# Third attention of a two-model kernel: values, query blocks and half of the output product moved between the heads, and score sum and maximum joined

### What does this kernel compute?

```python
def shared_kv(h, kv_norm, w_kv):
    hn = rms_norm(h, kv_norm)
    k, v = jnp.split(hn @ w_kv, 2, axis=-1)
    k = rotary(k.reshape(B, S, H, dh), jnp.arange(S), ROPE_DIM, ROPE_THETA_2)
...
def moba_attention(x, w_q, w_o, kb, vb, k_mean):
    q = (x @ w_q).reshape(B, S, H, dh)
    q = rotary(q, jnp.arange(S), ROPE_DIM, ROPE_THETA_2) * (dh ** -0.5)
...
        s_own = jnp.einsum('bhqd,bhkd->bhqk', qi, k_own).astype(jnp.float32)
        s_own = jnp.where(k_pos[None, :] <= q_pos[:, None], s_own, neg_inf)
        p = jax.nn.softmax(jnp.concatenate([s_sel, s_own], axis=-1), axis=-1).astype(vb.dtype)
...
    return o @ w_o
...
            kb, vb, k_mean = shared_kv(h, kv_norm, w_kv)
            h = h + moba_attention(rms_norm(h, attn_norm[j]), w_q[j], w_o[j], kb, vb, k_mean)
        h = h + hier_moe(rms_norm(h, ffn_norm[layer]), ...)
```

### What was edited?

The heads become a loop of eleven steps, and other work of the stage is written into it. Only the first two value blocks and the first two query blocks still come before it. The other two value blocks stand in steps 0 and 1, query blocks 2 and 3 in steps 2 and 4, and the rotations of blocks 1, 2 and 3 in steps 0, 3 and 5. The output product is cut in two by its input chunks: four products over chunks 0 to 3 (`woa`) and four over chunks 4 to 7 (`wo`), each with one quarter of a weight tile and its own addition into the residual. The first two of `woa` stand in steps 8 and 9, the rest behind the heads. The split of the heads' outputs into high and low parts (`SPLIT2`) is laid between the heads too. On VectorE the scaled score plus mask (one instruction) and the two maxima (two instructions) become two instructions, each of which adds the mask, scales by a negative factor and reduces by a minimum; the exponential on ScalarE then takes scale -1. `mS` moves from the buffer `sq` to the arena. PSUM banks 0 to 3 serve the heads and 4 to 7 the rest. The diff leaves out bookkeeping of semaphore counts.

```diff
@@ -476,24 +476,75 @@
         if n >= 1:
             plan_next(("mkrot", n - 1), "dve")
     plan_next(("mkrot", 3), "dve")
-    for j in range(2):
-        for tt in range(2):
-            plan_next(("mv", j, tt), "act")
-    for n in range(4):
-        plan_columns("mq", n, "act", 2, n // 2, 2 * (n % 2))
-        if n >= 1:
-            plan_next(("mqrot", n - 1), "dve")
-    plan_next(("mqrot", 3), "dve")
-    for h in range(8 + 3):
-        if h < 8:
-            plan(("mscore", h), "dve", h % 2)
-        if 2 <= h < 10:
-            plan(("mturn", h - 2), "act", 2 + h % 2)
-        if h >= 3:
-            plan(("mpv", h - 3), "act", 4 + h % 2)
-    turn[0] = 6
-    for n in range(4):
-        plan_columns("wo", n, "dve", 2, n // 2, 2 * (n % 2))
+
+    HEADS2 = 8
+    FILL2 = {0: ("mv", 1, 0), 1: ("mv", 1, 1), 2: ("mq", 2), 4: ("mq", 3), 8: ("woa", 0), 9: ("woa", 1)}
+    ROT2 = {0: 1, 3: 2, 5: 3}
+    SPLIT2 = {5: (0,), 6: (1,), 7: (2, 3), 8: (4,), 9: (5,), 10: (6,)}
+
+    def plan_block_stage():
+
+        act = [("mv", 0, 0), ("mv", 0, 1), ("mq", 0), ("mq", 1)]
+        dve = [("mqrot", 0)]
+        for s in range(HEADS2 + 3):
+            if s < HEADS2:
+                dve.append(("mscore", s))
+            if s in ROT2:
+                dve.append(("mqrot", ROT2[s]))
+            if s in FILL2:
+                (dve if FILL2[s][0] == "woa" else act).append(FILL2[s])
+            if 2 <= s < HEADS2 + 2:
+                act.append(("mturn", s - 2))
+            if s >= 3:
+                act.append(("mpv", s - 3))
+        dve += [("woa", 2), ("woa", 3)] + [("wo", n) for n in range(4)]
...
+        for key in (("mv", 0, 0), ("mv", 0, 1), ("mq", 0), ("mq", 1)):
+            fill(key)
+        put(("mqrot", 0))
+        for s in range(HEADS2 + 3):
+            if s < HEADS2:
+                put(("mscore", s), s % 2)
+            if s in ROT2:
+                put(("mqrot", ROT2[s]))
+            if s in FILL2:
+                fill(FILL2[s])
+            if 2 <= s < HEADS2 + 2:
+                put(("mturn", s - 2), 2)
+            if s >= 3:
+                put(("mpv", s - 3), 3)
+        for key in [("woa", 2), ("woa", 3)] + [("wo", n) for n in range(4)]:
+            fill(key)
+
+    plan_block_stage()
     plan_moe(1)
     plan_norm(10)
 
@@ -665,9 +716,9 @@
     mv = area(2 * D, 2, D)
     mropes = area(2 * REAL, 2, REAL)
     mtmp = area(2 * 512, 2, 512)
-    mS = sq[:, :, :].rearrange("p a b -> p (a b)")[:, 0:3 * 384].rearrange("p (u w) -> p u w", u=3)
     mpT = area(2 * 384, 2, 384)
     mrot = area(2 * REAL, 2, REAL)
+    mS = area(3 * 384, 3, 384)
 
     pos[0] = 0
...
@@ -1546,41 +1597,70 @@
                 turned("mk", n - 1, mtmp[:, (n - 1) % 2, :])
         turned("mk", 3, mtmp[:, 1, :])
         pe.wait_ge(xn_ready, xn_base[7] + 8)
-        for j in range(2):
-            w = weights(("kv", 2 + j))
-            for tt in range(2):
-                rows(("mv", j, tt), w, 0, 512, xn, META + tt * P, META + (tt + 1) * P)
-        for n in range(4):
-            columns(("mq", n), xhr, xlr, REAL, "xq" if n == 0 else None)
-            if n >= 1:
-                turned("mq", n - 1, mtmp[:, (n - 1) % 2, :])
-        turned("mq", 3, mtmp[:, 1, :])
-        pe.wait_ge(rope_done, 6 + 8)
-        got(("mv", 1, 1))
-        for h in range(8 + 3):
-            if h < 8:
-                o = take(("mscore", h))
-                pe.matmul(o[:, 0:P], mq[:, h, 0:P], mk[:, h, 0:P], start=True, stop=True)
-                pe.matmul(o[:, P:384], mq[:, h, P:REAL], mk[:, h, :], start=True, stop=True).then_inc(psum_full, 1)
-            if 2 <= h < 10:
-                g = h - 2
+
+        def values2(j, tt):
+            rows(("mv", j, tt), weights(("kv", 2 + j)), 0, 512, xn, META + tt * P, META + (tt + 1) * P)
+
+        def half_product2(key, chunks):
+
+            o = take(key)
+            c0 = uses[key]["quarter"]
+            pe.wait_ge(wl_ready, c0 + 1)
+            for k in chunks:
+                pe.wait_ge(xl_ready, split_base["moba"] + k + 1)
+                for c in range(2):
+                    w = slice(2 * P * (k % 4) + P * c, 2 * P * (k % 4) + P * c + P)
+                    out_ = o[:, c * REAL:(c + 1) * REAL]
+                    pe.matmul(out_, wl[:, c0 % 4, w], xhr[:, k, :], start=(k == chunks[0] and c == 0), stop=False,
+                              skip_group_check=True)
+                    pe.matmul(out_, wh[:, c0 % 4, w], xlr[:, k, :], start=False, stop=False, skip_group_check=True)
+                    mm = pe.matmul(out_, wh[:, c0 % 4, w], xhr[:, k, :], start=False, stop=(k == chunks[-1]),
+                                   skip_group_check=True)
+            mm.then_inc(psum_full, 1)
+
+        for tt in range(2):
+            values2(0, tt)
+        columns(("mq", 0), xhr, xlr, REAL, "xq")
+        columns(("mq", 1), xhr, xlr, REAL)
+        turned("mq", 0, mtmp[:, 0, :])
+        for s in range(HEADS2 + 3):
+            if s < HEADS2:
+                pe.wait_ge(rope_done, 6 + 4 + s // 2 + 1)
+                o = take(("mscore", s))
+                pe.matmul(o[:, 0:P], mq[:, s, 0:P], mk[:, s, 0:P], start=True, stop=True)
+                pe.matmul(o[:, P:384], mq[:, s, P:REAL], mk[:, s, :], start=True, stop=True).then_inc(psum_full, 1)
+            if s in ROT2:
+                turned("mq", ROT2[s], mtmp[:, ROT2[s] % 2, :])
+            if s in FILL2:
+                key = FILL2[s]
+                if key[0] == "mv":
+                    values2(*key[1:])
+                elif key[0] == "mq":
+                    columns(key, xhr, xlr, REAL)
+                else:
+                    half_product2(key, range(4))
+            if 2 <= s < HEADS2 + 2:
+                g = s - 2
                 o = take(("mturn", g))
                 pe.wait_ge(mprob, g + 1)
                 for a, t in ((0, 0), (P, 1), (REAL, 1)):
                     mm = pe.transpose(o[:, a:a + P], mS[:, g % 3, a:a + P], const("ident"))
                 mm.then_inc(psum_full, 1)
-            if h >= 3:
-                g = h - 3
+            if s >= 3:
+                g = s - 3
                 o = take(("mpv", g))
+                got(("mv", g // 4, 1))
                 got(("mturn", g))
                 pe.matmul(o[:, 0:REAL], mv[:, 0, g * P:g * P + P], mpT[:, g % 2, 0:REAL], start=True, stop=True)
                 pe.matmul(o[:, P:REAL], mv[:, 1, g * P:g * P + P], mpT[:, g % 2, REAL:384], start=False, stop=True,
                           skip_group_check=True).then_inc(psum_full, 1)
+        for n in (2, 3):
+            half_product2(("woa", n), range(4))
         for n in range(4):
             if n == 3:
                 take(("logit", 1))
                 router_scores(1, range(4))
-            columns(("wo", n), xhr, xlr, REAL, "moba" if n == 0 else None)
+            half_product2(("wo", n), range(4, KC))
         experts(1)
         norm(10)
 
...
@@ -1995,31 +2075,47 @@
...
+        for s in range(HEADS2 + 3):
+            if s in FILL2 and FILL2[s][0] != "mv":
+                stay_ahead(FILL2[s])
+            if s < HEADS2:
+                act.wait_ge(dve_drained, uses["mscore", s]["drained"])
                 for t, (a, b) in enumerate(((0, P), (P, 384))):
-                    ins = act.activation(mS[:, h % 3, a:b], mS[:, h % 3, a:b], ACT.Exp, bias=nm[:, h % 2, t:t + 1],
-                                         accum_out=rsum[:, h % 2, t:t + 1])
+                    ins = act.activation(mS[:, s % 3, a:b], mS[:, s % 3, a:b], ACT.Exp, bias=nm[:, s % 2, t:t + 1],
+                                         scale=-1.0, accum_out=rsum[:, s % 2, t:t + 1])
                 ins.then_inc(mexp, 1)
-            if h >= 1:
-                drain(("mturn", h - 1), mpT[:, (h - 1) % 2, :], lambda o: o[:, 0:384])
-            for g in ([h - 2] if h >= 2 else []) + ([7] if h == 8 else []):
-                drain(("mpv", g), xn[:, g, META:T0], lambda o: o[:, 0:REAL])
-        split_input("moba", KC, xn[:, :, META:T0], xh[:, :, META:T0],
-                    lambda c: (act_drained, uses["mpv", 7]["drained"]))
+            for c in SPLIT2.get(s, ()):
+                act.wait_ge(act_drained, uses["mpv", c]["drained"])
+                act.wait_ge(psum_full, uses["mq", 3]["full"])
+                act.activation(xh[:, c, META:T0], xn[:, c, META:T0], ACT.Copy).then_inc(xh_ready, 1)
+            if s in FILL2 and FILL2[s][0] != "woa":
+                fill_drained(FILL2[s])
+            if 2 <= s < HEADS2 + 2:
+                drain(("mturn", s - 2), mpT[:, (s - 2) % 2, :], lambda o: o[:, 0:384])
+            if s >= 3:
+                drain(("mpv", s - 3), xn[:, s - 3, META:T0], lambda o: o[:, 0:REAL])
+        act.wait_ge(act_drained, uses["mpv", 7]["drained"])
+        act.activation(xh[:, 7, META:T0], xn[:, 7, META:T0], ACT.Copy).then_inc(xh_ready, 1)
+        for n in (2, 3):
+            stay_ahead(("woa", n))
         router_squares("wo", 0)
         experts(1)
         norm(10)
...
@@ -2648,25 +2744,29 @@
...
```

(126 more changed lines are left out.)

### Where does the old version spend its time?

One profiled execution on the slowest core, in us unless ns is written; L12 is line 12 of the kernel. 1 busy time (PEld: TensorE's weight loads), 2 busy tenths in 40 slices (PEclk: granted clock), 3 DMA queues, 4 the chain that ended last, 5 costly groups with the idle time before them and its releaser, 6 DMA issues.

```text
span 1644.9 us, 25202 instructions
## 1 busy us (share of the span) xinstructions
PE 1513.6 (92%) x9959; PEld 1162.7 (71%) x9959; DVE 830.1 (50%) x1305; ACT 596.1 (36%) x1048; POOL 192.0 (12%) x191
## 2 busy tenths in 40 slices
PE   7997899999789999889999899899898989999997
PEld 6775899999469999888989754444657864444544
DVE  6877576667767666685567411111555542111213
ACT  4555454444555444534544211111423521111111
POOL 1000332222514322300000000000200000000000
PEclk9997999999999999989999799999999989999998
DMA  9041354555124445435511699999724159999993
GB/s 390 2 154 51 142 205 154 198 193 205 52 98 159 178 181 204 154 113 195 198 59 52 256 387 429 428 429 428 296 103 154 52 232 424 429 429 429 428 428 136
DMA packets 28752, 379.72 MB, mean 231 GB/s; under 512 B 3446, under 2 KB 4854, under 8 KB 5888
## 3 DMA queue, kind: packets, MB, share of 16 engines
q1 hardware_dynamic: 27312, 373.99, 56.9%
q0 software_dynamic: 928, 4.30, 0.7%
q10 hardware_dynamic: 432, 0.32, 0.1%
HBM read 377.51 MB, written 1.09 MB: 230 GB/s over the span
## 4 chain that ended last, share of the span: by engine, by line
PE 65%; DMA 16%; DVE 11%; ACT 3%; POOL 2%; issue 2%; SPq 0%; DVEq 0%; POOLq 0%; ACTq 0%
DMA ring<-w_expert_dram 15%; PE psum L1478 13%; PE psum L1049 12%; PE psum L1051 12%; PE psum L1050 12%; PE psum L1471 2%; PE psum L1071 2%; DVE weight_low L2054 2%; POOL xn L996 1%; PE psum L1460 1%; PE psum L1371 1%; PE psum L1369 1%; PE psum L1370 1%; PE psum L1262 1%; ACT x_high L1656 1%
## 5 line engine op out<-in xcount | busy, mean ns | idle before, releaser
L1049 PE MATMUL psum<-x_high,weight_low 128*128 128x256 f32 (+1 forms) x1304 | 384.5, 295 | 34.3 <-DVE weight_low L2054 13.5
L1051 PE MATMUL psum<-x_high,weight_high 128*128 128x256 f32 (+1 forms) x1304 | 376.2, 289 | 0.0
L1050 PE MATMUL psum<-x_low,weight_high 128*128 128x256 f32 (+1 forms) x1304 | 376.0, 288 | 0.0
L2054 DVE TENSOR_TENSOR weight_low<-ring,weight_high 128x1024 fp32r<-128x1024 f32 x195 | 254.6, 1318 | 129.8 <-ACT weight_high L1625 129.3
L1049 PEld LDWEIGHTS psum<-x_high,weight_low 128*128 128x128 f32 x1304 | 251.7, 193 | 49.3 <-issue 21.0
L1478 PE MATMUL psum<-ring,xn 128*64 128x512 f32 x1152 | 259.8, 606 | 21.7 <-DMA ring<-w_expert_dram 21.5
L1625 ACT ACTIVATE weight_high<-ring 128x1024 fp32r<-128x1024 f32 x195 | 204.2, 1054 | 156.6 <-PE psum L1051 133.4
L1051 PEld LDWEIGHTS psum<-x_high,weight_high 128*128 128x128 f32 x1304 | 252.4, 194 | 0.0
L1050 PEld LDWEIGHTS psum<-x_low,weight_high 128*128 128x128 f32 x1304 | 251.3, 193 | 1.6 <-issue 1.2
L1478 PEld LDWEIGHTS psum<-ring,xn 128*64 128x64 f32 x1152 | 90.5, 140 | 187.4 <-issue 187.4
L1050 PE MATMUL psum<-hidden_low,weight_high 128*128 128x272 f32 (+1 forms) x512 | 145.8, 285 | 0.0
(11 more groups left out here) (323 smaller groups left out, 2061.0 us busy)
## 6 DMA issues: line engine op xcount, KB each, us to landing
ring<-w_expert_dram SPq DMA_DIRECT2D x108, 2048.0 KB, 16.3
ring<-w_dense_dram SPq DMA_DIRECT2D x68, 2048.0 KB, 8.2
arena<-scratch_dram POOLq DMA_DIRECT2D x1, 3328.0 KB, 23.3
constants_sb<-constants_dram SPq DMA_DIRECT2D x1, 1559.5 KB, 11.9
hT<-x_dram SPq DMA_DIRECT2D x1, 1088.0 KB, 5.1
out_dram<-xn SPq DMA_DIRECT2D x8, 128.0 KB, 1.8
constants_sb<-constants_dram SPq DMA_DIRECT2D x1, 848.0 KB, 15.2
arena<-scratch_dram POOLq DMA_DIRECT2D x1, 832.0 KB, 13.8
```

The costliest lines, as they stand in the source:

```text
L1049: pe.matmul(o, wl[:, c % 4, cols], high, start=start, stop=False)
L1050: pe.matmul(o, wh[:, c % 4, cols], low, start=False, stop=False)
L1051: return pe.matmul(o, wh[:, c % 4, cols], high, start=False, stop=stop)
L2054: v.tensor_tensor(split_view(wl, (name, j), c), quarter_view((name, j), q), split_view(wh, (name, j), c).bitcast(F32), ALU.subtract).then_ ...
```

### How long did it take before?

| | |
|---|---|
| time, median of 3 runs | 1642.81 us (1642.01 to 1643.01) |
| profiled execution, own time | 1646.81 us |
| its span | 1644.9 us |
| TensorE busy | 1513.6 us, 92% of the span |
| VectorE busy | 830.1 us, 50% |
| ScalarE busy | 596.1 us, 36% |
| mean granted TensorE clock | 0.961 |
| chain that ended last | TensorE 65%, DMA 16%, VectorE 11% |

### What did the forecast say?

TensorE work was taken as the bound: 68 us where 83.4 pass before the output product, at most 15.4 to gain; with 5.5 kept back, 10 gained, giving 1633 us, range 1624 to 1641.

### What happened to the run time?

Run time stayed within half a per cent, down by 0.47%.

The changed kernel takes 1635.52 us (median of 12 runs, 1630.44 to 1639.99) against 1643.24 us for the kernel before (12 runs, 1640.09 to 1646.67). The ratio is 0.9953, with a 95% interval of 0.9942 to 0.9964: 7.7 us faster. The profiled execution took 1635.37 us.

A forecast was written before the change was run, and what follows sets the result against it.

The forecast's parts named there:

- The limit: Values, query blocks and heads: 68 us of TensorE work where 83.4 pass before the output product, at most 15.4 gained.
- The stop at the last rotation: Between query blocks and heads, TensorE was read as standing for 4.2 us before the change.
- What would be left over: Up to the output product, 5.5 us kept back: first head 2.5, two inner rotations 1.5 to 2 each, some unfilled rounds.
- the rounds without a filler: Head rounds with no other work woven in: some of the 5.5 us kept back, given no size of their own.
- The joined instruction: In the heads, the fused maximum shortens VectorE's part of each round by about 0.4 us, most of it hidden.
- The tail: Experts run against their weight stream, which begins with the loop; an earlier loop should move the whole tail.
- The way it could have gone wrong: Queue waits halve TensorE's clock through 25 us of two value and two query blocks: about 1658 us; slower 0.08.
- Room on the other engines: Among the heads VectorE and ScalarE, busy 15 of 23 us, have room for four more additions and the splits.

### Why was the prediction right, and where a term was off?

The main cause: the new order gives TensorE work to do where it had waited. From the first value matmul of the stage to the end of the heads its idle time fell from 10.5 to 6.3 us, and with fewer and shorter stops its granted clock rose from 0.94 to 0.98 (half clock for 3.6 us instead of 10.2), so that the same matmuls took 69.8 instead of 72.9 us. That is the gain: 7.2 us in the stretch from the first value matmul to the first expert matmul, 7.7 us in the time (1643.24 to 1635.52 us). With the new order alone, score and maxima left in three instructions, the stretch is 5.6 us shorter than before; with the joined instruction alone it is 2.6 us shorter; with both, 7.2. In the times the new order alone reached a ratio of 0.9954 to the kernel before (interval 0.9931 to 0.9978), the joined instruction alone 0.9986 (0.9968 to 1.0003).

- **The limit.** The forecast set 68 us of TensorE work (values, query blocks and an estimate for the heads) against 83.4 us that pass, so at most 15.4 us to gain. The 68 us were right: when one more stop was taken away, by laying the first rotation under a query block, TensorE was busy 68.1 us for the same work, at a clock of 1.00. The stop at the last rotation was read as 4.2 us from a window and was 5.2 us in the waits, which leaves the difference of 15.4 as it is.
- **What would be left over.** The forecast kept back 5.5 us and so expected a gain of 10. Left over were 8.1 us (76.1 - 68): this is the term that was too small. Its stops were well sized one by one: 2.1 us before the first head (2.5 forecast), 1.4 and 1.5 us at the two rotations inside the rounds (1.5 to 2 each). But 5.5 us is what these three come to at their lowest and leaves nothing for the rounds without a filler; with 1.3 us of waits for ScalarE the stops came to 6.3 us. What was missing altogether is the clock, which the sum put at nothing: behind the first stop it was at half for 3.6 us, which cost 1.7 us. In a kernel that lays that one rotation under a query block, 1.9 us of stop and 1.7 us of clock went together in the trace. The Trainium skill tells of this in "TensorE: Matmul & The Clock Gate", section "HAM oscillation — how this bites in real kernels": a wait for data between groups of matmuls can throttle the engine again, so that the next group starts slow. The trace agrees in part: the rotation's matmuls behind the 2.1 us stop took 1.70 us instead of 0.87, but with the new order alone two stops of as much were not followed by half clock.
- **The joined instruction.** The forecast called its share mostly hidden. Alone it brought 2.6 us, on top of the new order 1.6 us (127.0 to 125.4): a fifth of the gain, more than "mostly hidden" says. VectorE's busy time fell by 0.5 to 0.6 us a head, where 0.4 was forecast. In the kernel before, the shorter VectorE part took away a wait of 2.8 us for the division, and ScalarE became the next limit with 1.1 us; in the new order it shortened the stops for the rotations, from 6.3 to 5.0 us. The Trainium skill says in "VectorE: DVE Perf Modes", section "Two Vector instructions with no wait between them", that an operation which also writes out its accumulator is two instructions; the trace agrees, with 16 accumulator reads of 83 ns beside the 16 joined instructions of 355 ns on average.
- **The tail.** That an earlier loop moves the whole tail held. From the first expert matmul to the end 304.3 us passed before and 305.4 after; the traces of this study range from 304.0 to 308.0. That the stream begins with the loop is true of most of it: in the trace after, three tiles of 2 MB are issued right behind the output product, 21.6 us ahead of the loop, and have landed some 4 us ahead of it; then DMA stands (share 0.04 and less) until the loop begins, and from 20 us into the loop its share is 1.00 for some 240 us. From one trace to another the tail differs by as much as half the gain, for a reason that these runs do not show.
- **The way it could have gone wrong.** Half clock through all 25 us of woven values and query blocks did not come. It came for 3.6 us only, and it ended within the value block behind the stop, where TensorE had no gaps.
- **Half products.** They count less than they look. With the output product left whole behind the heads the heads ended 2.3 us later, but what follows up to the expert loop took 47.2 us instead of 49.4; the stretch was 125.6 us, as with the change, and the time no different (ratio to before 0.9946, interval 0.9927 to 0.9964). The product ran at full clock there (1.00 for 0.93) and the low clock fell on the router. That alone does not explain it: with the new order alone the product ran at 1.00 as well, and the part behind the heads still took 49.6 us.
- **Room on the other engines.** The forecast gave VectorE and ScalarE room for four more additions and the splits among the heads. That held in the main: of TensorE's 6.3 us of stops after, 1.3 us are for ScalarE, the rest for the rotations.

What stays open: which stop brings the clock down. In both traces of the change and in the one with the product whole it fell behind the first of three stops (2.1 us), before the first head. With the new order alone, where the three are 2.11, 2.05 and 2.17 us, it stayed at 1.00 behind the first two and fell behind the third, for the same 3.6 us. With the first rotation covered the longest stop was 1.5 us, and the clock did not fall before the end of the heads.

### What carries over to other kernels?

For a latency-bound pipeline of small steps, count the matmul work of the stage and the time that passes: the difference is all that laying other work into the gaps can give, and each dependence that still stands bare in an in-order queue, here a rotation of three VectorE instructions, takes its part back. Price a stop of TensorE at its length and the slow clock that may follow; here 2.1 us of stop came with 1.7 us of slow matmuls, though not behind every such stop. Where a gain is half a per cent and runs spread as widely, compare one stretch of the trace between two fixed instructions, and look for what is given back behind it. Before saying that a cost is absent from one trace, follow the clock through the whole stretch: it may have moved.

### What did the runs show of the hardware?

- The same stop of 2.1 us ahead of the same matmuls was followed by half clock in three traces and not in a fourth, where half clock came behind a later stop of 2.2 us and lasted as long (3.6 us). A place in the program does not settle where the clock falls. From the values to the end of the heads half clock came once in each of seven traces, in or behind a stop of 2.1 us or more; the eighth had no stop above 1.5 us and no half clock.
- Once router scores had begun, matmuls of 1 and 20 columns, the clock fell to half in all eight traces: in six during the first group of scores or at most 1.3 us behind it, with the last block of the output product at half clock for a part; in two (the product whole, and the new order alone) only in the second group, behind the product, which so ran at 1.00.
- A joined add, scale and minimum over 128 or 256 columns, read from PSUM, took 0.29 and 0.42 us, as long as the plain maximum over the same columns before (0.29 and 0.42 us). So joining them saved about the whole 0.56 us of the separate sum: VectorE's busy time over eight heads fell by 4.1 us in the kernel before (40.87 to 36.79) and by 4.9 us in the new order (46.77 to 41.87). The accumulator read of 0.08 us starts together with the next instruction in the trace (both at 1268.09 in the first head of the kernel before with the joined instruction).
